# A hybrid two-layer block on one core: part of the modulation product moved from TensorE to VectorE and its units reordered

## The diff under test

Modulation groups (four units, 2048 columns each) are computed in the order 0, 1, 4, 2, 5, 3 of their columns, so that groups 2 and 4 in the new numbering are the last layer's columns 2048 to 6143. These two are no longer products on TensorE: VectorE multiplies each slice of weights with SiLU(c), one value per partition, and adds the slices up in SBUF; four products with ones per group then sum over the partitions. The eight units of the two groups alternate with units that TensorE still does: the VectorE units follow chunks 0, 2, 4, 6 and 9, 11, 13, 15. The products with ones come at chunks 8 and 16. The slots, and the place of the xbc units among the loads, are the same.

```diff
+        MOD_COLS_OF = [0, 1, 4, 2, 5, 3]
+        MOD_SUMS = (2, 4)
+        mod_at = [8, 4, 9, 5, 10, 6, 11, 7, 12, 16, 13, 17, 14, 18, 15, 19, 20, 21, 22, 23]
+        SUM_AT = {8: 2, 16: 4}
         for u in range(XBC // COLS):
             mine, other = (0, 2) if u % 2 == 0 else (2, 0)
-            at = MOD_FIRST + 4 * u
-            early += [("xbc", u)] + [("mod", q) for q in range(at, min(at + 4, 2 * MODU))]
+            early += [("xbc", u)] + [("mod", q) for q in mod_at[4 * u:4 * u + 4]]
             early_slots += [mine, other, 1, other, 1]
...
                 kind, m = early[n]
-                return (mod_mm, m + 1) if kind == "mod" else (cv_mm, 4 * (m + 1))
+                if kind == "xbc":
+                    return cv_mm, 4 * (m + 1)
+                return (mod_sum, mod_summed(m)) if m // 4 in MOD_SUMS else (mod_mm, mod_done(m))
...
+        def mod_sum_dve(dve, q):
+            g, u = divmod(q, 4)
+            n = U_EARLY["mod", q]
+            unit_wait(dve, n)
+            w = unit(n, k=2)
+            if u:
+                dve.wait_ge(mod_sum, mod_summed(q) - 1)
+            for kk in range(2):
+                k = 2 * u + kk
+                for half in range(2):
+                    cs = slice(half * 1024, (half + 1) * 1024)
+                    acc = mod_acc[g][:, cs]
+                    if k == 0:
+                        ins = nc.vector.tensor_scalar(acc, w[:, kk, cs], silu_c[:, k, 0:1], None, ALU.mult)
+                    else:
+                        ins = nc.vector.scalar_tensor_tensor(acc, w[:, kk, cs], silu_c[:, k, 0:1], acc, ALU.mult, ALU.add)
+                    if kk + half < 2:
+                        link(dve, ins)
+            ins.then_inc(mod_sum, 1)
+
+        def mod_sum_pe(pe, g):
+            pe.wait_ge(mod_sum, mod_summed(4 * g + 3))
+            pe.wait_ge(mod_ev, g - 1)
+            for j in range(4):
+                mm = nc.tensor.matmul(psum[mod_bank(g)][32 * j:32 * j + 2, :], lhsT=consts[:, C_ONE:C_ONE + 2],
+                                      rhs=mod_acc[g][:, j * COLS:(j + 1) * COLS], start=True, stop=True,
+                                      skip_group_check=True)
+            mm.then_inc(mod_mm, 1)
...
         def mod_after(c):
-            return range(MOD_FIRST + c, min(MOD_FIRST + c + 1, 2 * MODU))
+            return [q for q in mod_at[c:c + 1] if q // 4 not in MOD_SUMS]
+
+        def mod_sum_after(c):
+            return [q for q in mod_at[c:c + 1] if q // 4 in MOD_SUMS]
...
+                if c in SUM_AT:
+                    mod_sum_pe(pe, SUM_AT[c])
                 mod_pe(pe, mod_after(c))
...
                 st.then_inc(cv_out, 1)
+                if c - 1 in SUM_AT:
+                    mod_dve(dve, [4 * SUM_AT[c - 1] + 3])
                 mod_dve(dve, mod_after(c))
+                for q in mod_sum_after(c):
+                    mod_sum_dve(dve, q)
```

More of the change, by code:

```diff
@@ L189, in hybrid_block @@
         mod_mm = sem("mod_mm")
+        mod_sum = sem("mod_sum")
         cv_mm = sem("cv_mm")
@@ L219, in used, with mod_summed, mod_done @@
             return (moe_gate, moe_up, moe_down)[which], MB[l] + last_block(l, w) + 1
+        def mod_summed(q):
+            return sum(g < q // 4 for g in MOD_SUMS) * 4 + q % 4 + 1
+        def mod_done(q):
+            sums = sum(g < q // 4 for g in MOD_SUMS)
+            return q + 1 - 3 * sums if q // 4 not in MOD_SUMS else 4 * (q // 4 - sums) + sums + 1
         def last_block(l, w):
@@ L265, in unit_source @@
                 if kind == "mod":
-                    l, r = divmod(m, MODU)
-                    c, k = r // 4 * MODC, m % 4 * 2
+                    l, c = divmod(MOD_COLS_OF[m // 4], MODG)
+                    c, k = c * MODC, m % 4 * 2
                     return a["mod_w"][l, :, c:c + MODC].rearrange("(p k) n -> p k n", k=KD)[:, k:k + 2, :]
@@ L379, in mod_pe @@
                 mm.then_inc(mod_mm, 1)
+        mod_acc = {2: region(A_BCT, MODC), 4: region(A_BCT + 2048, MODC)}
+        def mod_sum_dve(dve, q):
[25 more added lines that the diff above has]
+            mm.then_inc(mod_mm, 1)
         def mod_clear_dve(dve):
@@ L389, in mod_dve @@
                 if u == 3:
-                    dve.wait_ge(mod_mm, q + 1)
+                    dve.wait_ge(mod_mm, mod_done(q))
                     dve.wait_ge(mod_b_in[g % 2], 32 * (g // 2 + 1))
@@ L397, in mod_bias_pool @@
         def mod_bias_pool(pool, g):
-            l, c = divmod(g, MODG)
+            l, c = divmod(MOD_COLS_OF[g], MODG)
             for r in range(2):
@@ L443, in norm1_pool @@
             if l:
-                mod_wait(pool, MODG + 1)
+                mod_wait(pool, NG)
                 for s in range(2):
@@ L730, in hybrid_block @@
         dt_u = sem("dt_u")
-        dt_w = sem("dt_w")
         dt_l = sem("dt_l")
@@ L766, in dt_dve @@
             link(dve, nc.vector.tensor_scalar(w, u, 1.0, None, ALU.add))
-            nc.vector.tensor_scalar(m, w, 1.0, None, ALU.is_equal).then_inc(dt_w, 1)
-            dve.wait_ge(dt_w, 1)
+            nc.vector.tensor_scalar(m, w, 1.0, None, ALU.is_equal).then_inc(dt_x, 1)
+            dve.wait_ge(dt_x, 2)
             dve.wait_ge(dt_l, 1)
@@ L779, in dt_dve @@
                                     bc(nega.rearrange("p (d h) -> p d h", d=2), 1, NT), ALU.mult).then_inc(dt_A, 1)
-            nc.vector.tensor_scalar(lndt, dtf, DT_TINY, None, ALU.max).then_inc(dt_w, 1)
+            nc.vector.tensor_scalar(lndt, dtf, DT_TINY, None, ALU.max).then_inc(dt_x, 1)
         def decay_dve(dve):
@@ L803, in dt_act @@
             nc.scalar.activation(u, w, ACT.Exp, scale=-1.0).then_inc(dt_u, 1)
-            act.wait_ge(dt_w, 1)
+            act.wait_ge(dt_x, 2)
             nc.scalar.activation(lg, w, ACT.Ln).then_inc(dt_l, 1)
@@ L812, in decay_act @@
                                      ACT.Exp).then_inc(ex_ev, 1)
-            act.wait_ge(dt_w, 2)
+            act.wait_ge(dt_x, 3)
             nc.scalar.activation(lndt, lndt, ACT.Ln).then_inc(dt_l, 1)
@@ L1358, in norm2_pool @@
                 pool.wait_ge(at_q, 4)
-            mod_wait(pool, NG if l else MODG)
+            mod_wait(pool, NG)
             pool.dma_start(wrt[l][:, :, 0:EG], a["moe_w_group"][l].rearrange("(k p) n -> p k n", p=P)).then_inc(n2_in, 16)
```

## The computation

```python
D_MODEL, N_MOD, DEPTH = 1024, 6, 2
silu_c, silu_cc = jax.nn.silu(c), jax.nn.silu(c_ctx)[None]
for layer in range(DEPTH):
    last = layer == DEPTH - 1
    mod_l = jnp.split((silu_c @ mod_w[layer] + mod_b[layer])[:, None, :], N_MOD, axis=-1)
    mod_c = jnp.split((silu_cc @ mod_w[layer] + mod_b[layer])[:, None, :], N_MOD, axis=-1)
    sh1, sc1, g1, sh2, sc2, g2 = mod_l
    csh1, csc1, cg1, csh2, csc2, cg2 = mod_c
    a_l = modulate(x_lat, norm1_g[layer], sh1, sc1)
    a_c = modulate(x_ctx, norm1_g[layer], csh1, csc1)
    m_l, m_c = mixer(a_l, a_c, ...)      # layer 0: SSD with a 5-tap convolution; layer 1: attention
    x_lat = x_lat + g1 * m_l
    f_l = modulate(x_lat, norm2_g[layer], sh2, sc2)
    if last:
        x_lat = x_lat + g2 * hier_moe(f_l, ...)
    else:
        ...                              # the context stream too, with cg1, csh2, csc2, cg2
```

## Baseline

| what | value |
|---|---|
| median of 3 runs | 1723.33 us |
| span of the profiled execution | 1724.4 us |
| PE busy | 1548.5 us (90%) |
| DVE busy | 622.3 us (36%) |
| ACT busy | 373.6 us (22%) |
| 40 to 220 us (most of the convolution stage): PE | 177.84 of 180 us |
| 40 to 220 us: DVE | 75.66 of 180 us |
| 40 to 220 us: DMA share, by 20 us | 0.62 to 0.84 |
| chain that ended last, whole span | PE 57%, DMA 34%, DVE 6% |

### One profiled run, no edit

How to read it: one execution, slowest core, us unless ns; L and a number is a source line. 1 busy time by engine, 2 the same in 40 slices (tenths; PEclk the granted TensorE clock), 3 DMA queues, 4 the chain that set the end, 5 groups by cost and what they waited for, 6 DMA issues and landing times.

```text
span 1724.4 us, 21683 instructions
## 1 busy us (share of the span) xinstructions
PE 1548.5 (90%) x8536; PEld 791.9 (46%) x8536; DVE 622.3 (36%) x1314; ACT 373.6 (22%) x766; POOL 214.3 (12%) x233
## 2 busy tenths in 40 slices
PE   5999999999999899999887787899999998888786
PEld 3434344455544455545344343445555544344343
DVE  2534347888732315312111111758522211111112
ACT  2311147988510100000000000228110000000000
POOL 2010002222110011011001012111001011001001
PEclk9999999999999999999999999999999999999999
DMA  9587767933489699999999999842699999999995
GB/s 374 222 327 275 275 220 203 331 129 132 144 282 287 245 379 424 427 426 425 427 427 426 427 427 415 333 174 58 232 359 425 416 425 427 425 427 426 425 426 230
DMA packets 144656, 572.67 MB, mean 332 GB/s; under 512 B 22939, under 2 KB 79787, under 8 KB 113728
## 3 DMA queue, kind: packets, MB, share of 16 engines
q1 hardware_dynamic: 123888, 524.98, 76.4%
q0 software_dynamic: 14640, 26.03, 4.2%
q10 hardware_dynamic: 6048, 20.58, 3.6%
HBM read 543.01 MB, written 49.25 MB: 343 GB/s over the span
## 4 chain that ended last, share of the span: by engine, by line
PE 57%; DMA 34%; DVE 6%; issue 2%; ACT 1%; SPq 0%; POOL 0%; ACTq 0%; DVEq 0%; POOLq 0%
DMA mem<-in_moe_w_down_dram 19%; PE bank L2066 13%; DMA mem<-in_moe_w_gate_dram 12%; PE bank L640 9%; PE bank L2081 7%; PE bank L1007 6%; PE bank L952 4%; PE bank L2530 3%; PE bank L376 2%; PE bank L2640 2%; DMA mem<-in_mod_w_dram 1%; PE bank L974 1%; PE bank L985 1%; PE bank L2052 1%; DVE mem L1183 1%
## 5 line engine op out<-in xcount | busy, mean ns | idle before, releaser
L2066 PE MATMUL bank<-mem 128*64 128x256 f32 x4096 | 497.1, 394 | 68.7 <-DMA mem<-in_moe_w_gate_dram 40.5
L2066 PEld LDWEIGHTS bank<-mem 128*64 128x64 f32 x4096 | 284.4, 136 | 279.0 <-DMA mem<-in_moe_w_gate_dram 64.2
L2081 PE MATMUL bank<-mem 128*64 128x512 f32 x1040 | 241.8, 608 | 45.4 <-DMA mem<-in_moe_w_down_dram 41.5
L640 PE MATMUL bank<-mem 128*128 128x512 f32 x384 | 171.2, 598 | 1.3 <-DMA mem<-in_ssd_w_in_dram 1.3
L2263 ACT ACTIVATE mem<-bank 128x256 f32<-128x256 f32 x65 | 25.0, 384 | 669.9 <-PE bank L2066 663.5
L2003 POOL DMA_INDIRECT ys_dram<-mem x61 | 61.2, 1004 | 747.9 <-DVE mem L2345 713.6
L2081 PEld LDWEIGHTS bank<-mem 128*64 128x64 f32 x1040 | 71.9, 139 | 176.1 <-issue 121.4
L2345 DVE TENSOR_TENSOR mem<-bank,mem 128x512 f32<-128x512 f32 x65 | 45.0, 692 | 227.9 <-PE bank L2081 174.4
L2324 DVE TENSOR_TENSOR mem<-mem,bank 128x256 f32<-128x256 f32 x65 | 27.4, 421 | 266.6 <-PE bank L2066 156.9
L952 PE MATMUL bank<-mem 128*128 128x512 f32 x256 | 116.5, 598 | 0.0
L640 PEld LDWEIGHTS bank<-mem 128*128 128x128 f32 x384 | 70.8, 190 | 98.0 <-issue 95.8
(11 more groups left out here) (357 smaller groups left out, 1519.4 us busy)
## 6 DMA issues: line engine op xcount, KB each, us to landing
mem<-in_moe_w_up_dram SPq DMA_DIRECT2D x61, 2048.0 KB, 25.4
mem<-in_moe_w_gate_dram SPq DMA_DIRECT2D x61, 2048.0 KB, 25.7
mem<-in_moe_w_down_dram SPq DMA_DIRECT2D x60, 2048.0 KB, 26.6
mem<-in_mod_w_dram SPq DMA_DIRECT2D x24, 2048.0 KB, 8.5
ys_dram<-consts SPq DMA_DIRECT2D x55, 512.0 KB, 7.8
mem<-in_ssd_w_in_dram SPq DMA_DIRECT2D x10, 2048.0 KB, 9.2
mem<-ac_dram ACTq DMA_DIRECT2D x32, 512.0 KB, 4.3
mem<-in_ssd_w_out_dram SPq DMA_DIRECT2D x4, 2048.0 KB, 8.0
```

What stands on the lines that cost most here:

```text
L640: mm = nc.tensor.matmul(psum[c % 2][:, :], lhsT=w[:, k, (c % 4) * P:(c % 4 + 1) * P], rhs=aT[0][:, k, :], start=(k == 0), stop=(k == KD - 1))
L2066: mm = nc.tensor.matmul(bank[half * BR:(half + 1) * BR, 0:HF], lhsT=x[:, k], rhs=w[k][:, half::2], start=(k == 0), stop=(k == KD - 1), ski ...
L2081: mm = nc.tensor.matmul(bank[half * BR:(half + 1) * BR, :], lhsT=ht[:, k // 2, k % 2 * BR:(k % 2 + 1) * BR], rhs=w[:, k, half * COLS:(half ...
```

## On the chip

Slower: a run takes 1.2% more time than it did.

The changed kernel takes 1739.82 us (median of 4 runs, 1739.25 to 1743.75) against 1720.8 us for the kernel before (median of 4, 1717.82 to 1727.31): a ratio of 1.012, 95% interval 1.01 to 1.014. It is 19.0 us slower.

What follows compares the result with a forecast made beforehand. TensorE was taken to pace the convolution stage, with slot release deciding: 28 us of waits, less 1 already there, less 13 saved, made it 14 us longer. Forecast 1737 us, range 1716 to 1748.

Steps and rivals of the forecast that it cites:

- What bounds the stage: Convolution stage: TensorE sets the pace, 9.3 us a chunk; 15 us of units freed, about 2 put back, 13 less.
- The slot freed about 10 us after the products: Chunks 2 and 6: VectorE frees the slot about 10 us later, behind copy (0.6), taps (3.5) and four passes.
- The 8 us ahead of chunk 8: Slot held by VectorE at chunk 6: the xbc load adds 8.1 us, so TensorE stands for 8 us.
- the 5 us each ahead of chunks 12 and 16: Loads at chunks 10 and 14 queue behind one waiting for VectorE's unit; about 13 us for both, TensorE waits 5, twice.
- The first of the two waits of 8 us: Slot held by VectorE at chunk 2: the next xbc unit loads late and TensorE stands for 8 us.
- The 2 us for the products with ones at chunk 16: At chunk 16 these products wait some 2 us for VectorE's unit of chunk 15.
- The sum: Convolution stage: waits of 8 + 8 + 5 + 5 + 2 = 28, less 1 already there, less 13 saved: 14 us longer.
- The forecast of 14 us: Convolution stage: net lengthening of 14 us, from 28 us of waits less 1 and less 13.
- The later stages pass the delay on: Stages after the convolution: they hang on its end and pass its lengthening on.
- The way in which it would have been faster: Loads issued early enough to land within TensorE's shorter chunks: 13 us kept, 1710 us; faster by over 0.5%: chance 0.15.
- all 13 us: Convolution stage: TensorE's work on the path falls by 13 us, 15 freed less about 2 for products with ones.

## Looking back

### Why the prediction was right, and which terms of it were not

The main cause of the measured 19 us is this: in the changed kernel VectorE gives a modulation unit's slot back 9.5 us after the chunk's products (122.21 against 112.75), where TensorE gave it back 2.3 us after them (111.69 against 109.37). The next unit of the input projection loads into such a slot, or stands in the queue behind a load that does, so it lands late and TensorE stands: 18.4 us ahead of chunks 8, 12 and 16. Another 7.6 us it stands at the decays of chunk 3 (short products between the two halves of that chunk), for small operations of VectorE that come behind its modulation unit. With all units on TensorE and the slots only told free as late as that, the kernel took 1745.9 us, against 1720.6 both before and with that order of the units and no late release; it had 18.4 us of waits for those units and no added work on VectorE. With VectorE's sum put ahead of the taps, the same work took 1718.7 us; with its units at other chunks, so that the slots of the input projection's units were freed by TensorE, 1725.7 us.

Point by point:

- What bounds the stage: right. The step was that TensorE's own work sets the pace. Before the change it went through the 24 chunks with one gap of 1.3 us, and a modulation unit cost 1.9 us. The prediction had 15 us of products taken away and 2 put back. Measured: the modulation products fell from 38.0 to 22.8 us, and two groups of products with ones at 0.97 us came in, a net 13.3.
  The Trainium skill, "TensorEngine Tiling (Array Packing)", section "Theoretical Speedup", gives up to 4 times for an operand of at most 32 columns. The trace agrees: 16 instructions in four column groups take 1.83 us, 16 of full width 7.06, a factor of 3.9. Counted at their single duration of 592 ns, the 128 instructions taken away would have been 76 us instead of 15.
- The slot freed about 10 us after the products: right, 9.5. One pass over 1024 columns took 1.28 us, against the assumed 1.35 to 1.45. The 8 us ahead of chunk 8 were measured as 8.1, the 5 us each ahead of chunks 12 and 16 as 4.9 and 5.4; the loads for those two chunks were issued right behind another 2 MB load, as the prediction had it, and took 12.3 and 12.6 us.
- The first of the two waits of 8 us, forecast ahead of chunk 4: right in size (7.6) and wrong in place. TensorE stood at the decays of chunk 3, because VectorE works in order and had chunk 2's unit to wait for and to add up before the decays' small operations. The late unit of the input projection was hidden behind that.
- The 2 us for the products with ones at chunk 16: did not occur. No such wait is in the profile; ahead of chunk 16 TensorE had already stood 5 us for the input projection's unit, in which VectorE could catch up.
- The term that was missing: TensorE's clock. After each stop it worked at 1.2 GHz for a time. The chunk after an 8 us stop took 10.04 us for 7.06, those after stops of 5 us 9.43 and 9.29; the second half of chunk 3 took 5.31 for 3.44. In the group of the projection's products this is 8.6 us (171.2 to 179.8), and 1.0 in the decays' products, 9.6 together. The Trainium skill, "TensorE: Matmul & The Clock Gate", section "What's actually happening", has a clock of 1.2 GHz when idle that activity releases to 2.4; the trace agrees, with a granted clock of 0.50 in the 5 us behind 6.4 us of idling and 1.00 in a stretch that begins ten microseconds later, in the kernel with the slots told free late.
- The sum: 7.6 + 18.4 of waits, less 1.3 that was there, less 13.3 saved, plus 9.6 of lower clock makes 21.0; the stage began 1.2 us earlier in this execution (39.68 against 40.87), the last chunk started 20.0 us later, and the medians differ by 19.0. The forecast of 14 us had 2 too much in the last wait and lacked the 9.6 of the clock; the forecast time of 1737 us, reckoned from the earlier median of 1723.33, was 3 us short. That it came so close is in part luck: that median was 2.5 us higher than the one of the comparison, which hid half of the 5 us by which the loss itself was too small.
- The later stages pass the delay on: right. In the changed kernel, with the slots told free late, with VectorE's sum ahead of the taps and with its units at other chunks, the start of the last chunk moved by +20.0, +23.6, -1.1 and +5.9 us, and the medians by +19.0, +25.3, -1.9 and +5.2.
- The way in which it would have been faster, loads that land within the shorter chunks: it did not occur even with VectorE's sum ahead of the taps, where the slot was freed at the end of the chunk's products. There the load ahead of chunk 8 took 11.8 us and TensorE wanted it after 9.3; those ahead of chunks 12 and 16 took 8.1 and 8.3 us and came 0.7 and 0.9 us late.

What stays open: whether all 13 us can be had. No kernel was run in which neither the decays nor the loads of the input projection wait for VectorE.

### What to carry to other kernels

Work moved to an engine that is idle most of the time is still not free if that work holds a buffer: ask when the new engine gives the buffer back, counted from the old engine's release, and which load stands behind it in the queue. Place such work ahead of the engine's dependent chain where nothing waits closely for that chain (here the taps; it took back 21 us), and look for small operations of the same engine that another one waits for. A stop of TensorE can cost more than its length, since the work after it may run at the lower clock: here the chunks behind stops of 2.5 to 8.1 us took 1.6 to 3.0 us longer.

### What the runs showed that was not expected

- The price of a stop: with waits of 8.1, 5 and 5 us ahead of a chunk, the chunk itself took 3.0, 2.4 and 2.2 us longer, some 40% on top of the wait. With a wait of 1.3 us (kernel before) the chunk took 7.13 us, and nothing was added, nor with 2.1 us (slots told free late, chunk 16: 7.13 us); with 2.5 us (sum ahead of the taps, chunk 8) 8.83 us, which is 1.8 more. The price is not set by the length alone: in the kernel with the slots told free late, stops of 6.5 us each were followed by chunks of 9.04 and 10.05 us.
- In the changed kernel the same 2 MB load took 8.14 us ahead of chunk 8, 12.28 ahead of chunk 12 and 12.55 ahead of chunk 16; the last two were issued 0.6 and 0.4 us behind another 2 MB load. With the sum ahead of the taps the load ahead of chunk 8 took 11.83 us. It was issued at 111.85, and ScalarE's queue issued two loads of 512 KB at 111.90 and 112.26: the slot freed earlier made the load start together with these two. That they made it long is likely, and no run here separates it.
